# The prompt's normaliser sums on VectorE, half a query unit ahead of the third state read, idle products at TensorE's stops, and norms with folded scales

## The diff under test

- **Start:** x comes in one transfer; TensorE runs 10 products of the zeroed tile, not 4. `first_two` waits for the high part alone for two of a chunk's three products, and for the low part only ahead of the third.
- **Heads:** `prompt_sums` is one product that spreads the row of weights over the partitions; ScalarE copies it to `p0`, and VectorE multiplies the transposed keys by it with an accumulating sum, four operations behind its last state update. For heads 0 to 2 the first half of the next head's first query unit stands ahead of state read 2, and from then on each read is followed by the second half of one unit and the first half of the next. The second of the two row products moves behind the first score product.
- **Norms 0 and 2:** no `add_up` in `project_back`; VectorE adds the eight chunks up, and TensorE does one product of ones.
- **All norms:** VectorE multiplies by gain and reciprocal in one operation; ScalarE adds the bias and writes the high part at once (one operation instead of two); VectorE's low part adds the bias itself. The division by the width goes into the square. A root of one element loads the function table ahead of the squares. Behind the sum of squares TensorE runs 14 idle products (not in norm 3), and behind the 16 query tiles of PEER 8 of them; nobody reads what they write.
- **Small:** the copy of the sample tokens adds the two parts of x; GpSimd makes the low parts of the first two key units ahead of the six transfers.

```diff
@@ sync
-        for half in range(2):
-            cc = slice(half * DC // 2, (half + 1) * DC // 2)
-            sp.dma_start(x[:, cc, :], io["x"][:, cc, :]).then_inc(sem(f"x_in_{half}"), 16)
+        sp.dma_start(x, io["x"]).then_inc(sem("x_in"), 16)
@@ tensor: first_two
+                    if not tile:
+                        pe.wait_ge(sem("x_high"), x_count + kk + 1)
+                    mm(outs[tile], split[:, w_set, 0, w], xh[:, kk, :], kk == 0, False)
+                    mm(outs[tile], split[:, w_set, 1, w], xh[:, kk, :], False, False)
                     if not tile:
                         pe.wait_ge(sem("x_ready"), x_count + kk + 1)
-                    last = three(outs[tile], 2 * ((n0 + tile) % 2) + kk // 4, kk % 4 * P, xh[:, kk, :], xl[:, kk, :],
-                                 kk == 0, kk == DC - 1)
+                    last = mm(outs[tile], split[:, w_set, 0, w], xl[:, kk, :], False, kk == DC - 1)
...
+        def idle_products(n, out):
+
+            for _ in range(n):
+                mm(out, ident, const[:, 0:256])
...
+        def add_once(li):
+
+            pe.wait_ge(sem("ln_added"), li // 2 + 1)
+            return mm(sum_bank(li, 0), ones, sq[:, DC - 1, :])
@@ project_back
-                if m >= 2:
-                    add_up(li, m - 2)
@@ norm
-            for k in range(0 if li % 2 else DC - 2, DC):
-                last = add_up(li, k)
+            if li % 2:
+                for k in range(DC):
+                    last = add_up(li, k)
+            else:
+                last = add_once(li)
...
             last.then_inc(sem("ln_var"), 1)
+            if li < 3:
+                idle_products(14, pb[:, 2 if li % 2 else 3, 256:512])
@@ peer
             project_x(2 * PH, 2 * L + 1)
+            idle_products(8, pb[:, 3, 256:512])
@@ start
-        for _ in range(4):
+        for _ in range(10):
             mm(pb[:, 3, 0:TP], den[:, 0:P], den)
@@ project_qk
-        def project_qk(h, u):
+        def project_qk(h, u, parts=(0, 1)):
+            for m in parts:
+                if m == 0:
+                    qk_unit[0] = next_unit()
...
+                if m:
+                    last.then_inc(units_used, 1)
@@ prompt_rows, prompt_scores
-            mm(pb[:, 3, TP:2 * TP], sel4[0:HA, h, :], rows[0:HA, 6, 0:TP]).then_inc(sem("rows_spread"), 1)
...
+                if c == 0:
+                    mm(pb[:, 3, TP:2 * TP], sel4[0:HA, h, :], rows[0:HA, 6, 0:TP]).then_inc(sem("rows_spread"), 1)
@@ prompt_sums
-            for c in range(HC):
-                mm(pb[:, 0, c:c + 1], wk[:, 0, c * P:(c + 1) * P], ones_col, True, False)
-                last = mm(pb[:, 0, c:c + 1], wk[:, 1, c * P:(c + 1) * P], ones_col, False, True)
-            last.then_inc(sem("n_done"), 1)
+            mm(pb[:, 0, 0:TP], sel4[0:HA, h, :], rows[0:HA, 7, 0:TP]).then_inc(sem("n_row"), 1)
@@ heads
             prompt_sums(h)
+            if h < HA - 1:
+                project_qk(h + 1, 0, (0,))
             for b in range(2, NSM):
                 sample_step(h, b)
...
-                    project_qk(h + 1, b - 2)
+                    project_qk(h + 1, b - 2, (1,))
+                    if b < 5:
+                        project_qk(h + 1, b - 1, (0,))
...
-                        pe.wait_ge(sem("n_kept"), h + 1)
+                        pe.wait_ge(sem("n_weights"), h + 1)
@@ scalar: norm
+            nc.scalar.activation(root[:, 0:1], col("eps", 0), ACT.Sqrt)
...
-                nc.scalar.activation(x[:, c, :], x[:, c, :], ACT.Identity, bias=col(NORMS[li][1], li // 2 * DC + c),
-                                     scale=col(NORMS[li][0], li // 2 * DC + c)).then_inc(sem("x_full"), 1)
-                if c and li < 3:
-                    x_high(li + 1, c - 1)
+                if li < 3:
+                    nc.scalar.activation(xh[:, c, :], x[:, c, :], ACT.Identity, bias=b).then_inc(sem("x_high"), 1)
@@ scalar: heads
-            act.wait_ge(sem("n_done"), h + 1)
-            nc.scalar.copy(n_prompt[:, h, :], pb[:, 0, 0:HC]).then_inc(sem("n_kept"), 1)
+            act.wait_ge(sem("n_row"), h + 1)
+            nc.scalar.copy(p0, pb[:, 0, 0:TP]).then_inc(sem("n_weights"), 1)
@@ vector: norm
+                if units is not None and c:
+                    dve.wait_ge(sem("ln_sum"), DC * li + c + 1)
+                    total = sq[:, DC - 1, :]
+                    ins = V.tensor_tensor(total, x[:, 0, :] if c == 1 else total, x[:, c, :], ALU.add)
...
-                V.tensor_tensor(x[:, c, :], x[:, c, :], rstd, ALU.mult).then_inc(sem("ln_scaled"), 1)
-                if c >= 3 and li < 3:
-                    x_low(li + 1, c - 3)
+                V.scalar_tensor_tensor(x[:, c, :], x[:, c, :], col(NORMS[li][0], li // 2 * DC + c), rstd, ALU.mult,
+                                       ALU.mult).then_inc(sem("ln_scaled"), 1)
+                if c >= 2 and li < 3:
+                    x_low(li + 1, c - 2)
...
-            V.tensor_tensor(xl[:, c, :], x[:, c, :], xh_f[:, c, :], ALU.subtract).then_inc(sem("x_ready"), 1)
+            V.scalar_tensor_tensor(xl[:, c, :], x[:, c, :], b, xh_f[:, c, :], ALU.add, ALU.subtract).then_inc(
+                sem("x_ready"), 1)
@@ vector: heads
+            dve.wait_ge(sem("n_weights"), h + 1)
+            for c in range(HC):
+                last = V.scalar_tensor_tensor(hn[:, c, :], k[:, c, 0:TP], 1.0, p0, ALU.mult, ALU.mult,
+                                              accum_out=n_prompt[:, h, c:c + 1])
+            link(last)
+            V.engine_nop().then_inc(sem("n_kept"), 1)
@@ gpsimd
         pool.wait_ge(sem("ln_sum"), 2 * DC)
+        for u in range(2):
+            low_one(U_KV + u)
         pool.dma_start(kw[:, :, :, 0:WINDOW - 1], io["kw_in"]).then_inc(sem("kw_in"), 16)
...
-        lows(U_KV, U_BO)
+        for u in range(U_KV + 2, U_BO):
+            low_one(u)
```

More of the change, by code:

```diff
@@ L320, in _build @@
     rstd = top[:, n_x:n_x + T]
+    root = top[:, n_x + T:n_x + T + 1]
     n_w3 = NK * TP
@@ L655, in _ @@
         pe.wait_ge(sem("den_cleared"), 1)
-        for _ in range(4):
+        for _ in range(10):
             mm(pb[:, 3, 0:TP], den[:, 0:P], den)
         project_x(2, 0)
-        for half in range(2):
-            pe.wait_ge(sem(f"x_in_{half}"), 16)
+        pe.wait_ge(sem("x_in"), 16)
         pe.wait_ge(sem("gate_in"), 64)
@@ L683, in _ @@
         banks[0] = 2
-        def project_qk(h, u):
-            w = next_unit()
-            for m in range(2):
+        qk_unit = [None]
+        def project_qk(h, u, parts=(0, 1)):
+            for m in parts:
+                if m == 0:
+                    qk_unit[0] = next_unit()
+                w = qk_unit[0]
                 out = next_bank()
@@ L692, in project_qk @@
                               k == 0, k == HC - 1)
-            last.then_inc(units_used, 1)
+                if m:
+                    last.then_inc(units_used, 1)
         def project_v(h, u):
@@ L985, in store_y @@
             cc = slice(half * DC // 2, (half + 1) * DC // 2)
[L986 removed]
+            act.wait_ge(sem("x_full"), cc.stop)
             act.dma_start(io["y"][:, cc, :], x[:, cc, :]).then_inc(sem("y_out"), 16)
         def norm(li):
+            nc.scalar.activation(root[:, 0:1], col("eps", 0), ACT.Sqrt)
             for c in range(DC):
                 act.wait_ge(sem("ln_centred"), DC * li + c + 1)
[L992 removed]
+                nc.scalar.activation(sq[:, c, :], x[:, c, :], ACT.Square, scale=D ** -0.5).then_inc(sem("ln_square"), 1)
             act.wait_ge(sem("ln_var"), li + 1)
[L994 to L995 removed]
+            nc.scalar.activation(rstd, sum_bank(li, 1), ACT.Sqrt, bias=col("eps", 0)).then_inc(sem("ln_std"), 1)
             for c in range(DC):
                 act.wait_ge(sem("ln_scaled"), DC * li + c + 1)
[L999 to L1006 removed]
+                b = col(NORMS[li][1], li // 2 * DC + c)
+                if li < 3:
+                    nc.scalar.activation(xh[:, c, :], x[:, c, :], ACT.Identity, bias=b).then_inc(sem("x_high"), 1)
+                else:
+                    nc.scalar.activation(x[:, c, :], x[:, c, :], ACT.Identity, bias=b).then_inc(sem("x_full"), 1)
+                    if c == DC // 2 - 1:
+                        store_y(0)
         def x_high(n, c):
[L1010 to L1011 removed]
             nc.scalar.copy(xh[:, c, :], x[:, c, :]).then_inc(sem("x_high"), 1)
@@ L1123, in _ @@
         high_at(U_IN)
+        act.wait_ge(sem("x_in"), 16)
         for c in range(DC):
-            if c % 4 == 0:
-                act.wait_ge(sem(f"x_in_{c // 4}"), 16)
             x_high(0, c)
@@ L1344, in norm @@
             for c in range(DC):
-                V.tensor_tensor(x[:, c, :], x[:, c, :], rstd, ALU.mult).then_inc(sem("ln_scaled"), 1)
-                if c >= 3 and li < 3:
-                    x_low(li + 1, c - 3)
-            for c in range(DC - 3, DC):
+                V.scalar_tensor_tensor(x[:, c, :], x[:, c, :], col(NORMS[li][0], li // 2 * DC + c), rstd, ALU.mult,
```

(15 more changed lines are left out.)

19 lines of the change are left out of this document (7 added, 12 removed).

## The program it belongs to

```python
def post_norm(x, sub, g, b):
    return layer_norm(DN_ALPHA * x + sub, g, b)      # four times: after mLSTM, PEER, attention, PEER

# mLSTM, per head; the prompt starts from a zero state, its outputs include n_new
    C_new = decay[..., None, None] * C + jnp.einsum('bshd,bshe->bhde', wk, vb)
    n_new = decay[..., None] * n + wk.sum(1)          # wk = ws * kb: weighted keys, summed over the tokens

# PEER: queries of the token, scores against sub-keys, top 16, gated experts
    q = (xt @ w_q).reshape(T, P_HEADS, 2, D_KEY // 2)
    sc = jnp.einsum('thpc,hpnc->thpn', q, subkeys)
```

## The kernel as it stood

| | |
|---|---|
| median of 3 runs | 2289.33 us |
| the profiled execution | 2289.86 us, of which the span on the core is 2288.1 us |
| TensorE (PE) busy | 2222.1 us (97% of the span) |
| VectorE, ScalarE, GpSimd busy | 1469.6, 1138.1, 970.8 us |
| mean granted clock of TensorE | 0.982 of full speed |
| HBM traffic | 193 GB/s over the span |

### Its profile

How to read it: one execution, slowest core, us unless ns; L and a number is a source line. 1 busy time by engine, 2 the same in 40 slices (tenths; PEclk the granted TensorE clock), 3 DMA queues, 4 the chain that set the end, 5 groups by cost and what they waited for, 6 DMA issues and landing times.

```text
span 2288.1 us, 45114 instructions
## 1 busy us (share of the span) xinstructions
PE 2222.1 (97%) x14316; PEld 1951.9 (85%) x14316; DVE 1469.6 (64%) x3154; ACT 1138.1 (50%) x2271; POOL 970.8 (42%) x810
## 2 busy tenths in 40 slices
PE   9999999899999999999999888999999999999997
PEld 8955556799999999888878777999999999888876
DVE  6335544239928999666756633199379997667656
ACT  6624332346664444555555543466644445555554
POOL 7801111269986666001200441789877662012000
PEclk9999999999999999999999989999999999999999
DMA  7548888445554444557855533445544445677652
GB/s 254 185 169 334 333 335 305 140 140 187 187 175 147 138 139 145 184 193 285 320 193 175 185 107 111 149 156 184 183 156 139 138 147 166 193 285 270 244 174 101
DMA packets 113940, 443.03 MB, mean 194 GB/s; under 512 B 14829, under 2 KB 15573, under 8 KB 104521
## 3 DMA queue, kind: packets, MB, share of 16 engines
q1 hardware_dynamic: 92856, 335.38, 43.6%
q0 software_dynamic: 18640, 105.52, 12.3%
q10 hardware_dynamic: 2368, 1.15, 0.2%
HBM read 400.40 MB, written 41.57 MB: 193 GB/s over the span
## 4 chain that ended last, share of the span: by engine, by line
PE 92%; DVE 2%; issue 2%; ACT 2%; POOL 2%; POOLq 0%; ACTq 0%; DVEq 0%
PE pa L435 79%; PE pb L435 13%; POOL split L1835 1%; DVE big L1657 1%; DVE halves L1657 0%; ACT big L1207 0%; ACT big L999 0%; PE pb L882 0%; DVE top L1343 0%; ACT big L1189 0%; ACT split L971 0%; ACT halves L1207 0%; PE pb L728 0%; DVE big L1702 0%; POOL big L1931 0%
## 5 line engine op out<-in xcount | busy, mean ns | idle before, releaser
L971 ACT CAST split<-raw 128x512 fp32r<-128x512 f32 x1176 | 723.7, 622 | 865.3 <-PE pa L435 798.5
L435 PE MATMUL pa<-xh,split 128*128 128x256 f32 (+1 forms) x5280 | 970.4, 284 | 19.6 <-DVE xl L1355 17.8
L1835 POOL TENSOR_TENSOR split<-raw,split 128x512 fp32r<-128x512 f32 x664 | 867.3, 1316 | 262.9 <-ACT split L971 221.2
L435 PEld LDWEIGHTS pa<-xh,split 128*128 128x128 f32 x5280 | 823.2, 190 | 24.7 <-issue 19.3
L435 PE MATMUL pa<-xl,split 128*128 128x256 f32 (+1 forms) x2640 | 745.1, 282 | 0.0
L435 PE MATMUL pa<-split,wsplit 128*128 128x512 f32 x3072 | 697.9, 389 | 0.0
L435 PEld LDWEIGHTS pa<-split,wsplit 128*128 128x128 f32 x3072 | 576.2, 188 | 121.1 <-issue 1.7
L1362 DVE TENSOR_TENSOR split<-raw,split 128x512 fp32r<-128x512 f32 x512 | 352.9, 691 | 247.0 <-ACT split L971 247.0
L435 PEld LDWEIGHTS pa<-xl,split 128*128 128x128 f32 x2640 | 501.9, 190 | 0.0
L1487 DVE TENSOR_SCALAR scb<-pa,top 128x128 f32<-128x128 f32 x512 | 168.3, 396 | 0.0
L435 PE MATMUL pa<-big,raw 128*128 128x264 f32 x640 | 161.0, 410 | 2.5 <-ACT big L1189 1.7
(11 more groups left out here) (276 smaller groups left out, 1476.7 us busy)
## 6 DMA issues: line engine op xcount, KB each, us to landing
raw<-in_units SPq DMA_DIRECT2D x636, 512.0 KB, 3.3
big<-in_state_in POOLq DMA_DIRECT2D x20, 1024.0 KB, 9.9
out_state_out<-big POOLq DMA_DIRECT2D x20, 1024.0 KB, 7.9
halves<-in_state_in POOLq DMA_DIRECT2D x12, 1024.0 KB, 8.4
out_state_out<-halves POOLq DMA_DIRECT2D x12, 1024.0 KB, 7.8
big<-x_rows POOLq DMA_DIRECT2D x16, 512.0 KB, 5.8
out_c_prompt<-big POOLq DMA_DIRECT2D x4, 1024.0 KB, 7.3
big<-in_skeys POOLq DMA_DIRECT2D x2, 1024.0 KB, 7.1
```

What stands on the lines that cost most here:

```text
L435: return pe.matmul(out, lhs, rhs, start=start, stop=stop)
L971: nc.scalar.copy(split[:, 2 * (n % 2) + half, 0, :], ring[:, slot, half * 512:(half + 1) * 512]).then_inc(high_done, 1)
L1835: nc.gpsimd.tensor_tensor(split[:, v, 1, :], ring[:, (a + k) % RING, o], split_f[:, v, 0, :], ALU.subtract).then_inc(low_done["pool"], 1)
```

## Forecast, written ahead of the run

TensorE, busy 97% of the span, bounds the kernel, so idle gaps and slow-clock products can be won; 6.4 + 1.9 + 7.1 + 2.0 - 0.9 - 0.3 = 16.2 gives 2273.1 us, 8-in-10 range 2264 to 2284.

## Timing with the edit

Faster: a run takes 0.63% less time than it did.

The changed kernel has a median of 2272.73 us over 4 runs (2271.07 to 2276.74), the kernel before, beside it, 2288.98 (2286.83 to 2289.82). The ratio is 0.9937, 95% interval 0.9925 to 0.995: faster by 0.6%, 16.3 us of medians, where 16.2 was forecast (2273.1). The profiled execution took 2271.07, its span 2269.2: 18.9 less than the span before.

What follows compares the result with a forecast made beforehand.

Steps and rivals of the forecast that it cites:

- Heads 0 to 2: From state read 2 to read 6: half units replace one-column passes and keep the clock; gains 3.2, 1.5 and 1.6, +6.4.
- the step with its bank stop: Heads 0 to 2, read, half unit, stop for a bank, half unit: 1.42 + 1.9 + 0.57 + 1.9 = 5.79.
- Head 3: Output tiles instead of a half unit, so the stop stays: taken as 0, bounds 0 and 3.2.
- The row product: Second row product behind the first score product keeps the clock at the scores: +1.9, bounds -1.1 and +3.1.
- Norms 0 and 2: Sums leave the tiles, idle products keep the clock for the query tiles: 3.55 a norm, +7.1 for two.
- the shorter chain: Norms, ScalarE one operation a chunk, not two: worth nothing by itself, since the idle products end behind it.
- Norm 1: GpSimd's low parts ahead of the six transfers give 1.07, the clock 0.9: +2.0, bounds 0 and 2.6.
- Scores: Sample queries' scores behind eight idle products: layer 0 +0.4, layer 1 -1.3, together -0.9.
- Start: Twenty zeroed passes end at worst at 10.7, 4.0 late: taken as -0.3, bounds -4.0 and +0.5.
- the clock that isn't kept: Rival, heads, scores and norms 0 and 2: a short stop still lets the clock fall; 2285.9, chance 0.11.
- VectorE's fused operation: Rival, three norms: multiplication by gain and reciprocal at half rate, 0.6 and more each; 2281, chance 0.04.
- The bank stops: Rival, nine places in the heads: copies queue behind a state's scaling, stop 2.57 not 0.57; 2296.2, slower, chance 0.05.

Runs made afterwards that it cites:

- the kernel without stops: Against the changed kernel, ScalarE copies a query or key unit's first half as soon as it is done: 2262.03 us, 0.9889 of the kernel before.

## Afterwards

### Why the prediction was right, point by point

The total was right, 2273.1 for 2272.73, and its sign too. That it hit to 0.4 is luck: its terms were off by up to 2.2 in both directions and cancelled. The clock did what was forecast, and more: 51 us less at 1.2 GHz, where the prediction asked for some 24. But not every such microsecond is on the path (norm 1 above), and the clock is a smaller part of the gain than forecast: of the 18.9 some 8 go to it in stretches that the change touches (heads, start, the first tiles of norms 0 and 2, less norm 0's squares), some 8 to work and waits taken away (sums, norm 1, shorter chains, less the scores' idle products), and 2.7 to the two stretches that no run ties to the change (below).

- **Heads 0 to 2, 6.4 forecast, 4.18 measured.** The mechanism holds by the kernel without the half unit, the order of stops and the wait of 0.84 as well. The mis-sized term is the step with its bank stop: the stop was priced at 0.57, the idle time that a row shows, and half a unit at 1.9, half of the whole; by the kernel without stops one costs 0.81. So a step took 5.99, not 5.79, and read 6 came 4.31 behind read 5, not 4.15: 0.8 a head, less 0.1 that the forecast had rounded up, the 2.2 of the difference.
- **Head 3, 0 (up to 3.2), measured 1.60.** Behind the stop alone the stretch at 0.50 was 3.4 long and not 6.8. That is in part chance: with the stop and no one-column passes it was 3.4 in five kernels and 6.8 in two (12.01 and 11.89, as in the kernel before), with the passes 6.8 in both.
- **The row product, 1.9, measured 0.15.** The cause was right for heads 1 to 3 (six falls of six with the old order), two sizes were not. Head 0 paid 1.1, not 0.5: TensorE waits 1.00 for ScalarE's values there, and the product that could have stood in that wait now stands behind it. And the clock is not safe with the new order: head 2 fell, 0.5 lost, where the other two gained 0.9; the prediction took that for one head of three, and over all kernels it was about that (8 of 30), but it had not priced the fall.
- **Norms 0 and 2, 7.1, measured 5.3.** The sums gave 1.8 a norm for 2.05, the first tiles 1.8 in norm 2 for 1.5. Norm 0 lost 1.7 at its squares, which the prediction named as a risk with that price and left out of the sum; the runs put it at 7 cases of 14. What failed is the reason given for the shorter chain being worth nothing, that the idle products end behind it: with fewer of them VectorE's low parts set the same end, so without the shorter chain it would have come later.
- **Norm 1, 2.0, measured 3.96.** The order on GpSimd's queue is the 1.07 of the prediction (1.1 by experiment). The rest, 2.9, had been taken as 0.9 for the clock, and it is not the clock that the idle products keep: without them the stretch is as short. It is the shorter chain, which the prediction had put at nothing: without idle products the first tile stands 7.47 behind the squares where the kernel before had 9.69, of which 1.1 are the order's; and two waits for GpSimd's low parts of the key units, which no term had, shrink to one of 0.55 to 0.68 further on. Timeline of TensorE in the kernel before, norm 1:

```profile
1304.75 0.39 PE L435 MATMUL pb<-split,xh 128*128 128x256 f32 x1 [0.96 <-POOL split L1835]
...
1308.09 0.39 PE L435 MATMUL pb<-split,xh 128*128 128x256 f32 x1 [0.96 <-POOL split L1835]
```

  Why they shrink was not tried by itself.
- **Scores, -0.9, measured -0.7.** Right for both layers; without the idle products layer 1's take 1.2 less.
- **Start, -0.3, measured +1.05.** The 20 passes took 7.39, not 9.4: they sped up on the way, and the real products, which begin 1.6 later than the earlier trace rows, then run at full clock. Timeline of TensorE in the changed kernel:

```profile
1.21 7.39 PE L434 MATMUL pb<-big 128*128 128x256 f32 x20 [1.21 <-DVE big L1614]
8.25 0.60 PE L434 MATMUL pa<-xh,split 128*128 128x264 f32 x2
```

- **Not foreseen, 3.4.** In the last norm ScalarE's operation a chunk is cheaper without the gain, 1.73 for four instead of 2.10 (0.69 in all). No run ties head 0's first unit (1.69) and the attention (0.98) to the change: the unit fell in six and held in five of the executions whose stop was not filled, and the attention took 43.5 to 47.6 in kernels that never touch it. The unit held in all four kernels that ran on one chip and fell in all four on another, so whether it is the chip or chance stays open.
- **Two slips that change nothing.** Read 6 of head 2 comes 23.23 behind read 2, not 23.26; and four sums of 0.3 to 0.4 are 1.2 to 1.6 a head, not 1.8 (they took 1.5, covered as forecast).

Of the rivals, the clock that isn't kept came true in part: at norm 0 and at head 2. VectorE's fused operation takes 0.43 for 0.37, far from twice as long. The bank stops did not reach the 1.8 more apiece that would have turned the sign, but the price they do have was the largest thing left in the kernel.

### What to carry to other kernels

A pause of TensorE can cost more than the pause: fill it with work that is due anyway if there is some (the half unit), with idle products if not, and look at both sides of a lone product that stands between two waits. It doesn't always: layer 1's scores ran at full clock behind a wait of 2.23, and filling it cost 1.2. Price a stop by a kernel that lacks it, or by the halves on both sides against the whole, not by the idle time in its row. And before idle products are counted out, ask what sets the end behind them: in norm 1 none, 10 and 14 gave the same time.

### What was not expected of the hardware

TensorE ran at 1.2 GHz for 13.5 us on end while it was busy all the time by the profile, at head 3's start in the kernel with the sums on TensorE and at head 2's in the kernel with `add_up` among the tiles, so a stretch without a pause is no proof against a low clock. The two windows, in this order:

```profile
327.80:341.30 13.50, 13.50 (x53) 11.58 (x52) 7.41 (x24) 4.95 (x6) 0.57 (x2) 0.50 0.19 78
...
262.85:276.35 13.50, 13.50 (x53) 11.62 (x52) 7.41 (x24) 4.95 (x6) 0.60 (x2) 0.50 0.33 134
```

The work ahead of it was products that fill little of the array: 8 columns at a time, and weights of 4 rows (the first of the two kernels, timeline of TensorE).

```profile
325.11 1.06 PE L434 MATMUL pa<-big,top 128*128 128x8 f32 x8
326.09 0.69 PE L434 MATMUL pb<-scb 4*128 4x256 f32 x2
326.85 0.70 PE L434 MATMUL pb<-big 128*128 128x256 f32 x2
327.48 1.00 PE L434 MATMUL pb<-scb 4*128 4x256 f32 x2
```

Whether these small products are the cause was not tried. The same sequence kept the clock in 22 of 30 heads. Such coming and going fits the spread of a kernel's executions, up to 10 us: with `add_up` among the tiles, the shortest (2271.34) and the longest (2281.76) have mean granted clocks of 0.994 and 0.989, and a clock lower by 0.005 over 2275 us is some 11 us of lost work by an estimate from these numbers. Where in them it fell is not on record.
